# Nine more weight slabs of the first FFN's up projection in float32r halves, with a new order of its first two down slabs

## What was changed

Slabs 9, 13, 17, 21, 25, 29, 33, 37 and 41 of up were plain and are now halved, so all 38 slabs from the fourth round on are. The first two down slabs now go together: six banks of the first, the same six of the second, then one wait for the last round of up, and the last two banks of both. The lists, the conversion schedule and the counts follow from `UP_HALVED` by the same code.

```diff
-UP_HALVED = [6,7,8,10,11,12,14,15,16,18,19,20,22,23,24,26,27,28,30,31,32,34,35,36,38,39,40,42,43]
+UP_HALVED = [6,7,8,9,10,11,12,13,14,15,16,17,18,19,20,21,22,23,24,25,26,27,28,29,30,31,32,33,34,35,36,37,38,39,40,41,42,43]
...
-    def slab_rows(n, order=range(KT), free={}):
+    def slab_rows(n):
         rows_ready(n)
-        for m in order:
-            if m in free:
-                pe.wait_ge(k.u_done, free[m])
+        for m in range(KT):
             last = row_part(n, m, False)
         last.then_inc(k.slab_used, 1)
...
-    for kk in range(FT - 2):
-        if kk == 0:
-            slab_rows(D0, (6, 7, *last_up), {last_up[2 * i]: FT - 2 + i for i in range(3)})
-        else:
-            slab_rows(D0 + kk)
+    for kk in range(2):
+        rows_ready(D0 + kk)
+        for m in (6, 7, *last_up[:4]):
+            if kk == 0 and m in (last_up[0], last_up[2]):
+                pe.wait_ge(k.u_done, FT - 2 + (m == last_up[2]))
+            row_part(D0 + kk, m, False)
+    pe.wait_ge(k.u_done, FT)
+    for kk in range(2):
+        for m in last_up[4:]:
+            last = row_part(D0 + kk, m, False)
+        last.then_inc(k.slab_used, 1)
+    for kk in range(2, FT - 2):
+        slab_rows(D0 + kk)
     tail_rows(D0 + FT - 2)
```

## What the kernel has to compute

```python
def conv_ffn(h, up, conv_w, conv_b, down):
    u = causal_dwconv(h @ up, conv_w, conv_b)      # 3 taps
    gate, val = jnp.split(u, 2, axis=-1)
    return (jax.nn.silu(gate) * val) @ down

for i in range(DEPTH):
    ...
    ffn = conv_ffn(rmsnorm(h, f_norm_pre[i]), f_up[i], f_conv_w[i], f_conv_b[i], f_down[i])
    h = h + rmsnorm(ffn, f_norm_post[i])
```

## The kernel as it stood

| | before |
|---|---|
| time, median of 3 | 630.99 us |
| time of the profiled execution | 632.73 us |
| its span, slowest core (core 6) | 630.9 us |
| spans of the 8 cores | 626.5 to 630.9 us |
| TensorE busy | 606.6 us (96%) |
| VectorE busy | 418.0 us (66%) |
| ScalarE busy | 338.7 us (54%) |
| up's halved matmuls, first to last start | 329.1 to 420.5 us |
| first FFN's down matmuls, first to last start | 420.8 to 475.4 us |

### Profiler output for the unedited kernel

The page is one execution under the profiler, slowest core; times in us unless marked ns, Lnnn a source line. Parts: engine busy times, 40 slices in busy tenths (PEclk is TensorE's granted clock), DMA queues, the critical chain, the costliest instruction groups (busy, mean ns, idle before and its releaser), DMA issues.

```text
span 630.9 us, 10571 instructions; the slowest of 8 cores (626.5 to 630.9 us)
## 1 busy us (share of the span) xinstructions
PE 606.6 (96%) x3963; PEld 510.9 (81%) x3963; DVE 418.0 (66%) x882; ACT 338.7 (54%) x706; POOL 11.6 (2%) x26
## 2 busy tenths in 40 slices
PE   6999989999999999999999999989999999999995
PEld 5798879897979798989999999989999988333341
DVE  3787878686867777575568999897656462134452
ACT  4574783737474654545565765766547251133341
POOL 0000000000000000000010000000003000000000
PEclk8999899999999999999999999999999999999998
DMA  8835364444536261699758678687770945899992
GB/s 221 293 92 177 91 165 100 136 108 126 139 97 161 73 173 61 185 334 342 248 160 257 209 209 236 203 249 234 225 223 18 270 132 138 277 281 310 338 318 91
DMA packets 37804, 121.44 MB, mean 192 GB/s; under 512 B 4408, under 2 KB 8698, under 8 KB 37754
## 3 DMA queue, kind: packets, MB, share of 16 engines
q1 hardware_dynamic: 33482, 116.50, 60.3%
q10 hardware_dynamic: 4272, 4.28, 3.0%
HBM read 120.43 MB, written 0.33 MB: 191 GB/s over the span
## 4 chain that ended last, share of the span: by engine, by line
PE 68%; DVE 14%; ACT 7%; issue 5%; DMA 4%; SPq 0%; DVEq 0%; ACTq 0%
PE ps L305 10%; PE ps L320 10%; PE ps L724 9%; PE ps L299 5%; PE ps L297 5%; PE ps L298 5%; PE ps L321 4%; PE ps L563 3%; DMA more<-in_slabs 3%; DVE cv L1511 3%; DVE fwlo L275 3%; PE ps L663 2%; PE ps L591 2%; PE ps L584 2%; PE ps L408 2%
## 5 line engine op out<-in xcount | busy, mean ns | idle before, releaser
L297 PE MATMUL ps<-hs,whi 128*128 128x512 f32 x192 | 78.0, 406 | 0.0
L299 PE MATMUL ps<-hs,wlo 128*128 128x512 f32 x192 | 75.3, 392 | 0.0
L298 PE MATMUL ps<-hs,whi 128*128 128x512 f32 x192 | 75.2, 392 | 0.0
L320 PE MATMUL ps<-hs0h,fwhi 128*128 128x388 f32 x232 | 69.0, 366 | 0.6 <-DVE fwlo L275 0.6
L1239 DVE SCALAR_TENSOR_TENSOR cacc<-xbc,par,cacc 128x511 f32<-128x511 f32 (+3 forms) x96 | 63.8, 666 | 6.1 <-ACT cacc L859 3.8
L305 PE MATMUL ps<-hw,raw 128*128 128x194 f32 (+1 forms) x384 | 67.3, 331 | 0.0
L305 PEld LDWEIGHTS ps<-hw,raw 128*128 128x128 f32 x384 | 65.3, 192 | 0.6
L321 PE MATMUL ps<-hs0h,fwlo 128*128 128x194 f32 x232 | 58.6, 252 | 0.0
L275 DVE TENSOR_TENSOR fwlo<-more,fwhi 128x1024 fp32r<-128x1024 f32 x39 | 47.1, 1221 | 16.9 <-ACT fwhi L269 16.9
L320 PE MATMUL ps<-fh,fwhi 128*128 128x384 f32 x176 | 52.8, 372 | 2.0 <-DVE u L1481 2.0
L269 ACT ACTIVATE fwhi<-more 128x1024 fp32r<-128x1024 f32 x39 | 41.1, 1053 | 19.1 <-PE ps L321 19.1
(11 more groups left out here) (245 smaller groups left out, 1169.9 us busy)
## 6 DMA issues: line engine op xcount, KB each, us to landing
raw<-in_slabs SPq DMA_DIRECT2D x112, 512.0 KB, 6.8
more<-in_slabs SPq DMA_DIRECT2D x104, 512.0 KB, 7.3
csb<-cs_scratch ACTq DMA_DIRECT2D x8, 514.0 KB, 6.6
h<-in_x SPq DMA_DIRECT2D x8, 256.0 KB, 9.6
par<-in_par SPq DMA_DIRECT2D x1, 306.0 KB, 10.8
rows<-in_rows SPq DMA_DIRECT2D x1, 256.0 KB, 3.6
out<-down SPq DMA_DIRECT2D x2, 128.0 KB, 2.3
wdt<-in_wdt SPq DMA_DIRECT2D x1, 128.0 KB, 4.0
```

The source lines that it names most:

```text
L297: pe.matmul(ps[:, bank, :], wh, k.hs[:, c, 0, :], start=(c == 0), stop=False)
L298: pe.matmul(ps[:, bank, :], wh, k.hs[:, c, 1, :], start=False, stop=False)
L299: return pe.matmul(ps[:, bank, :], wl, k.hs[:, c, 0, :], start=False, stop=(c == KT - 1))
L320: pe.matmul(ps[:, bank, 0:2 * width], k.fwhi[i][:, w], halves, start=start, stop=False, skip_group_check=True)
```

## Expected

The prediction took up to be bound by TensorE and the VectorE and ScalarE loop at once. Slower rounds, 12 to 14 us, and changes at up's end summed to +11 to +15, likeliest +12.4: 643.4 us, range 639.5 to 647.5.

## Measured

Slower: a run takes 2.4% more time than it did.

| | before | after |
|---|---|---|
| time, median | 630.85 us (4 runs, 630.48 to 632.43) | 646.62 us (4 runs, 646.27 to 647.42) |
| ratio after to before | | 1.0238, 95% interval 1.0215 to 1.026 |
| spans of the 8 cores | 626.5 to 630.9 us | 641.9 to 644.4 us |
| TensorE busy, slowest core | 606.6 us | 604.7 us |
| VectorE busy | 418.0 us | 429.6 us |

The change costs 15.8 us, 2.4%. The profiled execution of before took 632.73 us, at the upper end of its timings, so the slowest core's span grows by 13.5 us only between the two profiles (630.9 to 644.4 us); the median of the eight spans grows from 628.1 to 644.1 us.

A forecast was written before the change was run, and what follows sets the result against it.

The forecast's parts named there:

- Nine replacements save TensorE 2.5 us, but up is bound by VectorE and ScalarE as well: In up, halved slabs take TensorE 2.33 instead of 2.61 us; VectorE and ScalarE's loop has no slack, 9.56 us per two rounds.
- A round of two low halves costs VectorE 5.49 us: In up, the VectorE and ScalarE loop takes 4.20 - 0.32 + 0.48 + 1.13 = 5.49 us a round; TensorE needs 4.66.
- The loop may close through TensorE, 2.6 + 2.4 + 0.6 = 5.6 us: In up's rounds: low half ready 2.6 us after the scaling, slab 2.4, copy and hand-overs 0.6, so 5.6 us.
- Some 17 rounds add 12 to 14 us: In up, some 17 rounds at 5.5 to 5.6 instead of 4.78 us add 12 to 14 us.
- The round before has one low half: In up, the round ahead of the some 17 slower ones still makes one low half; no size given.
- At up's end TensorE resumes 1.3 us later behind the last scaling, and a half clock worth 2.4 us may vanish: At up's end, TensorE resumes about 1.3 us later; the 2.3 us gap shrinks and a half clock worth 2.4 us may vanish.
- A falling clock in the new gaps would add more: In up's new TensorE gaps, a granted clock that falls would add more than the forecast sum; no size given.
- The strongest way to the other side: rounds stay at 4.7 us: In up, VectorE's round packs tighter; TensorE's saving and merged down slabs count, giving 627.5 us; chance of faster 0.04.

## Looking back

### Why the prediction was right in its direction and near the edge of its range

The forecast was 643.4 us, 639.5 to 647.5 us, and slower; the kernel takes 646.62 us against 630.85 us before. **The main cause** is one low half of a weight slab that VectorE makes behind each round's scaling, on a closed loop: scaling, low half, the slab that TensorE multiplies with it, ScalarE's copy of the low columns, next scaling. With nine more halved slabs the loop takes 5.74 us in each of 17 rounds, where the same 17 rounds took 4.82 us on average. Moving only that low half ahead of the scaling, all work the same, brought the round to 4.93 us (5.20 us in the last three) and the kernel from 646.62 to 633.18 us. Making the nine added low halves for an eighth of their columns, with all else in place, shortened the rounds that hold one by as much as VectorE's work, 0.94 us, and brought the kernel to 639.65 us.

The measured +15.8 us lies inside the stated range by its margin alone. The terms that the forecast names, 12 to 14 us for the rounds and about -1.1 us at the end of up, add up to +11 to +13 us; it put the sum at +11 to +15 us, and no term gives the last 2 us. The mechanism was right, and the size of the main term was not.

Point by point:

- *Nine replacements save TensorE 2.5 us, but up is bound by VectorE and ScalarE as well.* That up has a second limit was right. TensorE's saving shows nowhere: its matmuls of up were busy 107.5 us before and 108.8 us after, and it waits 17.2 us for low halves. Its whole busy time fell by 1.9 us, but mainly in the down projection, where the half clock went (53.0 to 50.5 us).
- *A round of two low halves costs VectorE 5.49 us.* That sum takes the wait for the copy as 0.48 us. With the halving it is 0.72 us, since the copy then waits for TensorE; the rest of the round is as summed. This loop through VectorE's own taps and the Silu would by itself take some 5.5 us (an estimate from the Silu's start, 363.18 us, and the copy's, 363.67 us), close to the forecast. It holds the same low half, so moving that low half shortened both loops.
- *The loop may close through TensorE, 2.6 + 2.4 + 0.6 = 5.6 us.* The mechanism was right and the sum too small. Measured are 2.62 us to TensorE's start, 2.59 us from there to the copy, and 0.53 us to the next scaling. The mis-sized term is the slab: within a slab the next product starts 0.09 us after a product with the low half, but the copy begins 0.29 us after the start of the last one (363.38 to 363.67 us). So the slab is worth the time from its first start to its last, 2.30 us, and 0.29 us for the last product to be done, which does not show while nobody waits for the slab. The Trainium skill, in "TensorE: Matmul & The Clock Gate", section "Step-by-step: what each phase is for", says that a matmul's drain through the array is hidden by the next matmul's fill; the 0.09 us to the next start and the 0.29 us behind the last one agree with a cost that shows only at the end of a stream.
- *Some 17 rounds add 12 to 14 us.* This is the step that failed. The 17 rounds add 15.8 us: (438.88 - 341.23) - (423.53 - 341.64) us, 5.74 us each instead of 4.82 us. The base of 4.78 us was a little low as well, since 17 rounds hold nine of the long ones (5.36 us) and eight of the short ones (4.20 us).
- *The round before has one low half.* Right; it takes 4.37 us (336.86 to 341.23 us) against 4.20 us.
- *At up's end TensorE resumes 1.3 us later behind the last scaling, and a half clock worth 2.4 us may vanish.* It resumes 1.4 us later (441.50 - 438.88 = 2.62 us against 424.74 - 423.53 = 1.21 us), its gap shrinks from 2.04 to 1.45 us (the forecast's 2.3 us is the idle time of the weight loads), and the half clock is gone. The net was forecast at about -1.1 us; seven of eight cores show -0.2 us from the last scaling to the end of down. With the 1.4 us of later resumption the half clock was thus worth 1.6 us, and 2.4 us was too much. Core 6 of before shows -1.1 us, which is no hit: its stretch at half clock cost no more than on the others, but its down products then ran some 2% slower to the end, with the granted clock at 1.00. The cause of that is open.
- *A falling clock in the new gaps would add more.* Not on the core that sets the time: with a gap of 0.87 us in every round the granted clock of the slowest core stayed at 1.00 from 328 to 434 us. Core 0, the only one of the eight where it fell there, had 0.50 from 344 to 346 us, behind gaps of 1.55 and 1.74 us at the start of the halved rounds; its halved rounds took 102.9 instead of 102.0 us. Before, a gap of 2.0 us was followed by the half clock on every core. The same page of the Trainium skill, section "What's actually happening", says that the clock takes one of two rates by how busy the array has been recently; the trace agrees, with 1.00 (2.4 GHz) and 0.50 (1.2 GHz).
- *The strongest way to the other side: rounds stay at 4.7 us.* It did not come about, and not even with the low half moved: the 17 rounds then took 4.97 us on average against 4.82 us before, since VectorE's own work filled them.

The order of the two down slabs is a gain and not a cost: by itself it took the kernel from 631.84 to 629.32 us. Halving by itself took it to 647.09 us, a single timing. The 2.5 us are not there beside the halving, as the second down slab's low half is then made only behind the last scaling.

### What to carry to other kernels

Where three engines hand a tile around, write down the closed loop and sum it from start to start, with the length of the last instruction wherever the next engine waits for the whole tile; busy shares of 67% on VectorE and 55% on ScalarE say nothing of it. Before moving work off an engine that looks full, look whether the engine that takes it on can place it in a wait of its own: with a low half behind the scaling the round was 0.81 us longer than with the same low half in the idle time ahead of it. Here even the better order left the rounds 3.4 us longer in all than before (89.5 against 86.1 us), as VectorE's own work then set the round. A saving on TensorE is worth nothing in a stage where another chain runs at the same period.

### What the runs showed of the hardware

That two periods agreed so closely, 9.56 us of TensorE and 9.56 us of the loop for two rounds, while TensorE showed no idle time, hid the second limit from busy shares; the chain of waits and VectorE's timeline showed it.

Regular gaps of 0.87 us in 5.74 us left the granted clock of the slowest core at 1.00 through 17 rounds. The first two halved rounds have larger gaps, 1.54 and 1.75 us on core 2 and 1.55 and 1.74 us on core 0, 4.3 us apart on both; core 2 kept 1.00 behind them, as did six more, and core 0 fell to 0.50 for a few us. Gaps of the same size thus had different outcomes, and the fall cost core 0 0.8 us in one round. With the halving alone one core of eight fell at the same place.

At the end of up one gap of 2.0 us was followed by the half clock on all eight cores of before, and one gap of 1.45 us on none of the eight after. On core 3 of before, only 9 matmuls started from 426 to 428 us at 0.50, against 14 and 16 in windows of 2 us at 1.00.

A matmul's end is later than the next start suggests: in a stream the next product started 0.09 us after a product with the low half, and the engine that waited for the last one began 0.29 us after its start.
